# Summing the sixteen heads of a sparse-attention index score with four TensorE matmuls side by side in column tiles of 32

### What is the reference?

```python
# IDX_HEADS = 16, IDX_DIM = 64, TOPK_MAX = 256, Q_BLOCK = 128
logits = jnp.einsum("bthd,bsd->bths", qib, k_idx) * IDX_DIM ** -0.5
score  = jnp.einsum("bth,bths->bts", wib * IDX_HEADS ** -0.5, jax.nn.relu(logits))
score  = jnp.where(adm[None], score, -jnp.inf)
_, sel = lax.top_k(score, k_sel)        # the keys over which attention then runs
```

### What was edited?

An item is now eight heads (all even or all odd ones) by sixteen tokens: the logits matmul still has 128 rows of output. The sum over an item's heads leaves only 16 tokens, so its stationary matrix is 128x32 instead of 128x128, and four consecutive items go to four different column tiles, partitions 32k to 32k+31 of the same PSUM bank. Each tile accumulates four items per segment. The number of logits matmuls, relus and sum matmuls stays the same, 576 each. The weights `w_idx` are now needed with (head, token) on the partitions, so each weight column is repeated 16 times and projected by four groups of 16 matmuls with 512 columns, in place of eight groups of 16 with 16 columns; VectorE picks the wanted entries out. The rest of the diff merges semaphores and is left out.

```diff
+    def item(n):
+        a, k = divmod(n % 16, 4)
+        r, g = (a + k) % 2, 2 * k + a // 2
+        return r, g, 8 * r + g
...
+        pool.wait_ge(p_ki, 8)
+        pool.wait_ge(d_wwi, 16)
+        for r in range(2):
+            last = pool.tensor_copy(out=W16[:, 16 * r:16 * r + 16, :].rearrange("p k (a b) -> p k a b", b=16),
+                                    in_=Wwi.rearrange("p k (a r) -> p k a r", r=2)[:, :, :, r].unsqueeze(3).to_broadcast([128, 16, 8, 16]))
+        last.then_inc(g_w16, 1)
...
-                T = n - 16
-                mm_k(ps[n % 4][:, 0:16], lambda kc: xnT[:, kc, T * 128:(T + 1) * 128], lambda kc: Wwi[:, kc, :], 16).then_inc(p_pr, 1)
+                r, th = divmod(n - 16, 2)
+                mm_k(ps[n % 4][:, :], lambda kc: W16[:, 16 * r + kc, :], lambda kc: xnT[:, kc, th * 512:(th + 1) * 512], 16).then_inc(p_pr, 1)
...
-                h, N = n % 16 + k, items_before(i) + n + k
+                N = items_before(i) + n + k
+                r, g, _ = item(n + k)
...
-                rows = slice(64 * (h % 2), 64 * (h % 2) + 64)
-                pe.matmul(ps[N % 4][:, :], lhsT=qx[rows, h // 2, i * 128:(i + 1) * 128],
+                rows = slice(64 * r, 64 * r + 64)
+                pe.matmul(ps[N % 4][:, :], lhsT=qx[rows, 8 * i + g, :],
                           rhs=kx[rows, sg * 512:(sg + 1) * 512], start=True, stop=True).then_inc(p_L, 1)
...
-                    pe.matmul(ps[4 + seg % 2][:, :], lhsT=Dm[i % 2][:, h, :], rhs=Rs[N % 8], start=h == 0, stop=h == 15).then_inc(p_S, 1)
+                    pe.matmul(ps[4 + seg % 2][32 * k:32 * k + 32, :], lhsT=Sm[i % 2][:, item(n + k)[2], :], rhs=Rs[N % 8],
+                              start=n % 16 == 0, stop=n % 16 == 12).then_inc(p_S, 1)
...
-                act.activation(out=Rs[N % 8], in_=ps[N % 4][:, :], func=AF.Relu, scale=absw[i % 2][:, h:h + 1]).then_inc(a_R, 1)
+                act.activation(out=Rs[N % 8], in_=ps[N % 4][:, :], func=AF.Relu, scale=absw[i % 2][:, item(n)[2]:item(n)[2] + 1]).then_inc(a_R, 1)
...
-            dve.tensor_copy(out=qx[:, n // 2, 512:1024], in_=ps[n % 4][:, :]).then_inc(v_pr, 1)
-        for T in range(8):
-            dve.wait_ge(p_pr, 17 + T)
-            dve.tensor_scalar(out=wsc3[:, T, :], in0=ps[(16 + T) % 4][:, 0:16], scalar1=1.0 / 32.0, scalar2=None, op0=ALU.mult).then_inc(v_wi, 1)
+            dve.tensor_copy(out=qx[:, 32:64, n // 2 * 16:n // 2 * 16 + 16], in_=ps[n % 4][:, :].rearrange("p (a b) -> p a b", b=16)).then_inc(v_pr, 1)
...
+        for n in range(4):
+            r, th = divmod(n, 2)
+            dve.wait_ge(p_pr, 17 + n)
+            dve.scalar_tensor_tensor(out=wsel, in0=ps[(16 + n) % 4][:, :].rearrange("p (a b) -> p a b", b=16), scalar=1.0 / 32.0,
+                                     in1=same16.unsqueeze(1).to_broadcast([128, 32, 16]), op0=ALU.mult, op1=ALU.mult).then_inc(v_ch, 1)
+            dve.wait_ge(v_ch, ch.up())
+            dve.reduce_sum(out=wT4[:, 4 * th:4 * th + 4, r, :], in_=wsel.rearrange("p (a g) b -> p a g b", g=8), axis=AX.X).then_inc(v_wi, 1)
...
-            dve.tensor_tensor(out=Dm[s2], in0=identb[:].unsqueeze(1).to_broadcast([128, 16, 128]),
-                              in1=sgnh[s2].unsqueeze(2).to_broadcast([128, 16, 128]), op=ALU.mult).then_inc(v_dm, 1)
+            for odd in range(2):
+                last = dve.tensor_tensor(out=Sm[s2].rearrange("p (a b) c -> p a b c", b=2)[:, :, odd, 16 * odd:16 * odd + 16],
+                                         in0=same16.unsqueeze(1).to_broadcast([128, 8, 16]),
+                                         in1=sgnh[s2].rearrange("p (a b) -> p a b", b=2)[:, :, odd].unsqueeze(2).to_broadcast([128, 8, 16]), op=ALU.mult)
+            last.then_inc(v_dm, 1)
```

More of the change, by code:

```diff
@@ L45, in build_program @@
     pow2_d = din("pow2", [128, 32])
+    same16_d = din("same16", [128, 16])
     g1bc_d = din("g1bc", [128, 2048])
@@ L120, in build_program @@
     vmean, vvar, vrstd, vtmp = Vs(8), Vs(8), Vs(8), Vs(8)
-    wsc = Vs(128)
+    wT, same16 = Vs(128), Vs(16)
     rmin, rmax, w0, lo0, mid, thr, tmpc = Vs(8), Vs(8), Vs(8), Vs(8), Vs(8), Vs(8), Vs(8)
@@ L131, in build_program @@
     hw3 = hw.rearrange("p (a b) -> p a b", a=8)
-    wsc3 = wsc.rearrange("p (a b) -> p a b", a=8)
+    wT4 = wT.rearrange("p (i r g) -> p i r g", i=8, r=2)
     cT0 = V(0, [4, 4096], BF16)
@@ L149, in build_program @@
     Wwi = V(176 * KB, [16, 16], BF16)
-    qx = V(180 * KB, [8, 1024], BF16)
+    W16 = V(96 * KB, [32, 128], BF16)
+    qx = V(180 * KB, [64, 128], BF16)
     WF = [V(s * 16 * KB, [16, 512], BF16) for s in range(2)]
@@ L159, in build_program @@
     admb = V(160 * KB, [512], F32)
-    Dm = [V(162 * KB + s * 4 * KB, [16, 128], BF16) for s in range(2)]
+    Sm = [V(162 * KB + s * KB, [16, 32], BF16) for s in range(2)]
+    wsel = V(164 * KB, [32, 16], F32)
     Mtm = V(170 * KB, [4096], BF16)
@@ L210, in build_program @@
     p_ct, a_ct = sem("p_ct"), sem("a_ct")
-    d_wp, d_wwi = sems("d_wp", 2), sem("d_wwi")
+    d_wp, d_wwi, g_w16 = sems("d_wp", 2), sem("d_wwi"), sem("g_w16")
     p_pr, a_pr, v_pr, v_wi = sem("p_pr"), sem("a_pr"), sem("v_pr"), sem("v_wi")
-    d_adm, v_dm, p_L, a_R, p_S, a_sc = (sem("d_adm"), sem("v_dm"), sem("p_L"), sem("a_R"),
+    v_dm, p_L, a_R, p_S, a_sc = (sem("v_dm"), sem("p_L"), sem("a_R"),
                                               sem("p_S"), sem("a_sc"))
@@ L216, in build_program @@
     d_qT, d_wuk, d_wuv = sems("d_qT", 4), sems("d_wuk", 2), sems("d_wuv", 2)
-    d_cs, d_ct, d_WF, p_fl, a_fe, d_fe = sem("d_cs"), sem("d_ct"), sems("d_WF", 2), sem("p_fl"), sem("a_fe"), sems("d_fe", 4)
+    d_cs, d_WF, p_fl, a_fe, d_fe = sem("d_cs"), sems("d_WF", 2), sem("p_fl"), sem("a_fe"), sems("d_fe", 4)
     d_ya, d_ga, d_gb = sem("d_ya"), sems("d_ga", 4), sems("d_gb", 4)
@@ L221, in build_program @@
                                                sem("p_To"), sem("a_yb"))
-    d_lgb, d_bsb, d_ws, v_ws = sem("d_lgb"), sem("d_bsb"), sem("d_ws"), sem("v_ws")
-    p_rw, v_B, a_vq, v_vs, a_vr, v_rs, v_ln = (sem("p_rw"), sem("v_B"), sem("a_vq"), sem("v_vs"), sem("a_vr"), sem("v_rs"),
-                                               sem("v_ln"))
+    d_bsb, d_ws = sem("d_bsb"), sem("d_ws")
+    p_rw, v_B, a_vq, v_vs, a_vr, v_ln = (sem("p_rw"), sem("v_B"), sem("a_vq"), sem("v_vs"), sem("a_vr"), sem("v_ln"))
     d_vg, d_ut, d_ys, p_sv, v_sv, v_ya = sems("d_vg", 2), sems("d_ut", 2), sem("d_ys"), sem("p_sv"), sem("v_sv"), sem("v_ya")
@@ L228, in build_program @@
     d_WO, d_xs, d_g2 = sems("d_WO", 4), sems("d_xs", 2), sem("d_g2")
-    p_o, v_h, a_s2, v_m2, a_r2, v_x2 = sem("p_o"), sem("v_h"), sem("a_s2"), sem("v_m2"), sem("a_r2"), sem("v_x2")
-    p_t2, a_e2, v_e2 = sem("p_t2"), sem("a_e2"), sem("v_e2")
-    d_WG, d_WU, d_WD, d_gf = sems("d_WG", 2), sems("d_WU", 2), sems("d_WD", 2), sem("d_gf")
+    p_o, v_h = sem("p_o"), sem("v_h")
+    d_WG, d_WU, d_WD = sems("d_WG", 2), sems("d_WU", 2), sems("d_WD", 2)
     d_WL = sems("d_WL", 4)
     p_f, a_si, v_ac, p_d, v_hd = sem("p_f"), sem("a_si"), sem("v_ac"), sem("p_d"), sem("v_hd")
-    a_sF, v_mF, a_rF, v_out, d_out = sem("a_sF"), sem("v_mF"), sem("a_rF"), sem("v_out"), sem("d_out")
+    v_out, d_out = sem("v_out"), sem("d_out")
+    def item(n):
+        a, k = divmod(n % 16, 4)
+        r, g = (a + k) % 2, 2 * k + a // 2
+        return r, g, 8 * r + g
     def items_before(i):
@@ L330, in sp_program @@
         sp.dma_start(out=pow2, in_=pow2_d).then_inc(d_c, 16)
-        sp.dma_start(out=gT, in_=lngT_d).then_inc(d_lgb, 16)
-        sp.dma_start(out=bT, in_=lnbT_d).then_inc(d_lgb, 16)
+        sp.dma_start(out=same16, in_=same16_d).then_inc(d_c, 16)
+        sp.dma_start(out=gT, in_=lngT_d).then_inc(d_c, 16)
+        sp.dma_start(out=bT, in_=lnbT_d).then_inc(d_c, 16)
         for T in range(32):
@@ L343, in sp_program @@
         sp.wait_ge(p_pr, 16)
-        sp.dma_start(out=admb, in_=admb_d).then_inc(d_adm, 16)
+        sp.dma_start(out=admb, in_=admb_d).then_inc(d_c, 16)
         for u in range(NU):
@@ L349, in sp_program @@
                 sp.wait_ge(d_cs, 16)
-                sp.dma_start(out=cT, in_=c_d).then_inc(d_ct, 16)
+                sp.dma_start(out=cT, in_=c_d).then_inc(d_cs, 16)
             sp.wait_ge(a_fe, u + 1)
@@ L395, in sp_program @@
                 sp.dma_start(out=g2, in_=g2bc_d).then_inc(d_g2, 16)
-        sp.wait_ge(p_t2, 16)
-        sp.dma_start(out=gf, in_=gfbc_d).then_inc(d_gf, 16)
+        sp.wait_ge(p_tr, 64 + 16)
+        sp.dma_start(out=gf, in_=gfbc_d).then_inc(d_g2, 16)
         for T in range(8):
@@ L454, in pool_program @@
             if grp == 0:
-                pool.wait_ge(v_x2, 8)
+                pool.wait_ge(v_xn, 32 + 8)
             f0, nf = (pidx - npan) * 2, npan * 2
@@ L506, in pe_program @@
         pe.wait_ge(g_xo, 8)
-        for n in range(24):
+        for n in range(20):
             if n >= 4:
                 m = n - 4
[L510 to L513, removed]
+                pe.wait_ge(a_pr if m % 2 == 0 else v_pr, m // 2 + 1)
```

(92 more changed lines are left out.)

### What did one profiled run look like?

The page is one execution under the profiler, slowest core; times in us unless marked ns, Lnnn a source line. Parts: engine busy times, 40 slices in busy tenths (PEclk is TensorE's granted clock), DMA queues, the critical chain, the costliest instruction groups (busy, mean ns, idle before and its releaser), DMA issues.

```text
span 3064.5 us, 54272 instructions; the slowest of 8 cores (3032.0 to 3064.5 us)
## 1 busy us (share of the span) xinstructions
PE 2819.0 (92%) x18566; PEld 1473.6 (48%) x18834; DVE 1424.1 (46%) x2556; ACT 1144.5 (37%) x2145; POOL 148.7 (5%) x136
## 2 busy tenths in 40 slices
PE   2878999999999898888889999999999999999998
PEld 1444433333433345777777744444444444444443
DVE  2663277775766674777776632215102102101205
ACT  3663366667876314666667700003000000000002
POOL 1000000000000000000000000000000000010010
PEclk9999999999999999999999999999999999999999
DMA  8445544345535783223112379974465472654572
GB/s 202 153 138 110 69 80 81 57 76 97 96 84 104 157 156 87 62 52 70 44 34 67 35 138 167 163 123 100 74 96 78 66 102 38 91 70 75 76 110 110
DMA packets 300295, 290.17 MB, mean 95 GB/s; under 512 B 46976, under 2 KB 264064, under 8 KB 293120
## 3 DMA queue, kind: packets, MB, share of 16 engines
q0 software_dynamic: 217280, 147.69, 37.2%
q1 hardware_dynamic: 82752, 138.99, 14.8%
HBM read 384.01 MB, written 50.33 MB: 142 GB/s over the span
## 4 chain that ended last, share of the span: by engine, by line
PE 83%; DMA 5%; issue 5%; DVE 3%; ACT 2%; another core or an unknown queue 1%; DVEq 0%; SPq 0%; ACTq 0%; POOL 0%; POOLq 0%
PE ps L105 49%; PE ps L547 14%; PE ps L580 4%; PE ps L544 4%; PE ps L665 3%; PE ps L655 3%; PE ps L560 3%; DMA arena<-x_all 2%; DMA arena<-w_ob 2%; ACT arena L910 1%; PE ps L479 1%; DVE arena L1146 1%; DMA g_s<-arena 1%; DMA arena<-w_in 1%
## 5 line engine op out<-in xcount | busy, mean ns | idle before, releaser
L105 PE MATMUL ps<-arena 128*128 128x512 bf16 (+1 forms) x9152 | 1711.3, 342 | 82.4 <-DMA arena<-w_in 27.3
L105 PEld LDWEIGHTS ps<-arena 128*128 128x128 bf16 x9344 | 817.5, 98 | 903.5 <-issue 103.7
L547 PE MATMUL ps<-arena 128*128 128x512 bf16 x2004 | 465.1, 384 | 8.2 <-ACT arena L847 3.4
L865 ACT ACTIVATE arena<-ps,arena 128x512 bf16<-128x512 f32 x576 | 361.8, 691 | 187.1 <-PE ps L560 177.8
L1038 DVE TENSOR_SCALAR_CACHE_REDUCE arena<-arena 128x512 bf16<-128x512 f32 (+7 forms) x160 | 418.0, 2613 | 19.8 <-DVE arena L1032 1.3
L910 ACT ACTIVATE arena<-ps 128x512 bf16<-128x512 f32 x576 | 321.5, 602 | 115.1 <-PE ps L655 110.2
L940 ACT ACTIVATE arena<-ps 128x512 f32<-128x512 f32 x88 | 52.6, 597 | 795.9 <-PE ps L105 795.8
L547 PEld LDWEIGHTS ps<-arena 128*128 128x128 bf16 x2048 | 201.7, 99 | 255.4 <-issue 21.3
L1217 DVE TENSOR_TENSOR arena<-ps,arena 128x512 bf16<-128x512 f32 x88 | 60.8, 691 | 542.6 <-PE ps L105 542.6
L1146 DVE TENSOR_TENSOR arena<-arena 128x512 bf16<-128x512 bf16 x576 | 234.7, 421 | 58.1 <-ACT arena L910 51.7
L665 PE MATMUL ps<-arena 128*128 128x129 bf16 x2304 | 230.7, 222 | 25.8 <-DVE arena L1146 10.8
(11 more groups left out here) (131 smaller groups left out, 1498.9 us busy)
## 6 DMA issues: line engine op xcount, KB each, us to landing
arena<-w_in POOLq DMA_DIRECT2D x23, 2048.0 KB, 20.8
arena<-x_all SPq DMA_DIRECT2D x32, 1024.0 KB, 5.0
arena<-w_ff_gate POOLq DMA_DIRECT2D x22, 1024.0 KB, 10.8
arena<-w_ff_up POOLq DMA_DIRECT2D x22, 1024.0 KB, 16.0
arena<-w_ff_down POOLq DMA_DIRECT2D x12, 1536.0 KB, 19.9
g_s<-arena SPq DMA_DIRECT2D x64, 256.0 KB, 4.7
arena<-g_s SPq DMA_DIRECT2D x64, 256.0 KB, 8.2
v_s<-arena SPq DMA_DIRECT2D x32, 256.0 KB, 2.5
```

Of the source, the lines that this page charges most:

```text
L105: last = pe.matmul(out, lhsT=lhsT(kc), rhs=rhs(kc), start=kc == 0, stop=kc == n - 1)
L547: mm = pe.matmul(ps[6 + u % 2][:, :], lhsT=WF[u // 8 % 2][:, kc, c * 128:(c + 1) * 128], rhs=xnT[:, kc, th * 512:(th + 1) * 512], start=kc ...
L865: act.activation(out=Rs[N % 8], in_=ps[N % 4][:, :], func=AF.Relu, scale=absw[i % 2][:, h:h + 1]).then_inc(a_R, 1)
```

### What were the times without the change?

| what | before |
|---|---|
| time, median of 3 runs | 3131.77 us (3069.96 to 3301.61) |
| the profiled execution | 3065.53 us, span 3064.5 us |
| TensorE matmul busy (PE) | 2819.0 us, 92% |
| TensorE weight loads (PEld, overlapping PE) | 1473.6 us, 48% |
| VectorE (DVE) / ScalarE (ACT) busy | 1424.1 us, 46% / 1144.5 us, 37% |
| chain that ended last, share of PE | 83% |
| mean granted TensorE clock of core 0 | 0.986 of full speed |

### What did the forecast say?

The prediction took TensorE to bound the stage: 75 us saved by side-by-side sum matmuls, 8 us lost to the longer entry, a few to ScalarE, net about 68, so from 3065 to 2997 us, 8 times in 10 between 2960 and 3065.

### Did it help?

The kernel now needs 1.5% less time.

The changed kernel is 1.5% faster: the ratio of its time to the time before is 0.9854, 95% interval 0.9812 to 0.9897 (fastest executions 3021.72 against 3065.18 us). The medians over all executions, 3114.61 and 3100.86 us, contain some in which one die ran at a lower granted clock (0.81 to 0.93 in those of the changed kernel), and are not compared.

What follows compares the result with a forecast made beforehand.

Steps and rivals of the forecast that it cites:

- That TensorE sets the pace of the stage and column tiles shorten it: Stage with the sum matmuls: TensorE bounds it, busy 150.8 of 154 us at first; time the sum matmuls give up shortens it.
- 0.52 us for each group of four: Sum matmuls: saving per group of four run side by side; over 144 groups 75 us, up to 95 with quicker weight loads.
- The model behind the number: Sum matmuls: four column tiles starting about 0.1 us apart, each streaming some 0.22 us, take about 0.52 instead of 1.04 us.
- A few us are lost: Between 680 and 880 us: stage falls to about 175 us with ScalarE busy 153, losing a few us to its order.
- ScalarE has room everywhere: Whole stage: ScalarE is never full, nearest between 680 and 880 us with 153.2 of 200 us busy.
- The entry, 8 us longer: Before the first logits: weight projection about 14 us instead of perhaps 8, plus VectorE's picking; together 8 us more.
- The strongest way to the other side: Sum matmuls: column tiles do not overlap at all, and the longer projection leaves 3073 us; no separate chance given.

### Why was the prediction right in its mechanism and too high in its gain?

The prediction said 2997 us, a gain of 68: 75 us from the matmuls side by side, less 8 for a longer entry. It also named a few us of loss to ScalarE, but 75 less 8 is already 67, so the 68 holds them only if the matmuls give more than 75. The fastest execution took 3021.72 us against 3065.18, and the ratio is 0.9854 (0.9812 to 0.9897): a gain of 1.5%, not of over 2%. In what follows the stretch is the one from the first to the last logits matmul, 667.7 us before and 611.5 after as a mean of the cores, and a cycle is the distance from one group of four logits matmuls to the next, of which the stretch has 143.

- **That TensorE sets the pace of the stage and column tiles shorten it: right, and the main cause.** Four sum matmuls in four column tiles take 0.33 us to the next start where four full-width ones took 0.87. Put into the same tile one after the other, with everything else of the change left in, they make the kernel 0.86% slower than the one before (ratio 1.0086, 1.0061 to 1.0111), and the stretch goes from 611.5 to 680.4 us. The overlap is worth those 69 us; the smaller matrices by themselves are worth nothing.
- **The size of it, 0.52 us for each group of four: right.** The timeline shows 0.54, or 77 us for 143 groups. The model behind the number was wrong, and the number came out by luck. It let the four start about 0.1 us apart, held back by weight loads, which would leave 0.52 us for a group. But four of them last 0.40 us together, each 0.39, so they start within about 0.01 us; then 0.32 us pass to the next full-width matmul, 0.1 more than between two full-width ones, so the 0.1 belongs to the change from column tiles to full width, once for a group. And the group before had cost 0.87 us to the next start, not the 1.04 of its row, which ends with the end of the last matmul. The two errors cancelled.
- **"A few us are lost" to ScalarE's order of work: this is the step that failed.** The prediction said that ScalarE has room everywhere and that only its order of work would cost something; the loss was 17.1 us. With half of the relu left out (256 of an item's 512 keys) the changed kernel's stretch falls by 17.1 us, the old kernel's by 1.2. So the release of TensorE made ScalarE the one that is waited for. On core 2, where the stretch falls by 18.4 us, 9.9 lie in the 35 cycles in which a projection unit needs a gelu and a square (4.22 us instead of 3.93), 4.1 in the 15 at the edges of the blocks of queries and 4.5 in the 93 others. The prediction compared busy sums, 153 us of ScalarE in 175, and read the difference as room. But the two engines wait for each other step by step, in program order. In a cycle with a square the first relu starts 0.53 us after the first logits matmul, and with gelu, square and three more relus it is 3.86 us more until the last relu ends: 4.4 us in all. Only then is the bank free into which the last logits matmul of the next group writes, which would start 0.2 us behind the group's first. Before, the next group began after 4.46 us, so this fitted; TensorE alone now needs 3.99 us, and it doesn't. In one cycle of four a copy of the score comes on top, and ScalarE alone then needs 4.34 us. The Trainium skill warns of it in one line: the page "TensorEngine Tiling (Array Packing)", section "PSUM Bottleneck", says that tiling speeds up TensorE but not the emptying of PSUM. The 17.1 us agree with it.
- **The entry, 8 us longer: 11.6 measured.** The old projection's eight groups of 16 columns were guessed at 8 us; VectorE took their results 0.40 us apart, so they needed 3.2. The new one needs four groups of 3.45, 13.8 us, and a last pick behind it; VectorE's fourth pick waits 1.97 us for its matmuls, so they are on the path. From the last query projection's cast to the first logits it was 3.87 us before and 15.8 after, on every core. What a shorter projection would give back stays open: with 60 of its 64 matmuls left out the first logits came only 4.3 us sooner, because four picks of 1.65 us and a load on the same semaphore lie right underneath.
- **The sum**: 77 us released, less 17.1 to ScalarE, less 11.6 at the entry, less some 4 that no run isolates, is 44, and the mean span over the cores fell by 44.6 us. The rest of the kernel took its earlier start over unchanged.

The strongest way to the other side, tiles that do not overlap, did not come about. Brought about by the order of the items, it gave 3085.5 us, above the 3073 us that was predicted for it: four matmuls in one tile took 0.97 us to the next start, not the old 0.87.

### What carries over to other kernels?

When two engines hand work back and forth in program order, price a faster step by the chain through both engines for one round, not by the busy share of the other one: ScalarE was busy for 77% of its fullest stretch, but in the cycles that mattered its own steps took 3.9 us, or 4.3 with a copy, against the 4.0 us to which TensorE's part fell. A layout that makes a matmul narrower should put consecutive matmuls into different column tiles, since the order of the items alone was worth 69 us here. Where a change needs its weights in a new layout, look for what stands under the step it adds: its picks and every load that shares their semaphore.

### What did the runs show of the hardware that was not expected?

- Column tiles start almost at once: four 128x32 matmuls in four tiles, 0.39 us each, lasted 0.40 us together. In one and the same tile narrow matrices are no cheaper than wide ones: four of them lasted 1.04 us, as four 128x128 ones did.
- A change of shape costs about 0.1 us. Fill matmuls of full width start 0.22 us apart; from full width to half of the rows, from there to column tiles, and back to full width it was 0.31 to 0.32 us from start to start. That is why four narrow matmuls in one tile took 0.97 us to the next full-width one, four wide ones 0.87, and why the stretch from the first to the last logits was 680.4 us there against 667.7.
- The weight loads are hardly shorter: the median load of 128x32 took 92 ns in column tiles, that of 128x128 98 ns. The page "TensorEngine Tiling (Array Packing)" of the Trainium skill, section "Restrictions", says that column tiling turns the fast weight load off. The trace doesn't contradict it, since the time per column is far higher, but no run here tells it from a time that every load takes whatever its width.
- A busy TensorE hid its waits: its share of the span was 92% before and after, while the cycles with a gelu and a square, from one group of four logits matmuls to the next, lost 0.23 us each in gaps shorter than one matmul's recorded 0.38 us. Only the distances between starts showed them.
